# Loading the modulation weights by channel block, and moving loads and casts, in an eight-core conv/gMLP layer

## The edit

1. `w_ada` for shift and scale is laid out by output channel block on the host (`w_mod`): one load of 1 MB now brings all that one block of 128 channels needs. VectorE forms the products with `c` for both shift and scale (eight operations of 256 elements for each block, in two partial sums), TensorE sums over partitions and adds the two, and shift and scale of the block are ready on their own. TensorE no longer multiplies `c` with the shift half.
2. ScalarE scales tile 0's x by its root and writes all eight blocks of tile 0's `hT`; VectorE did both the scaling and half of the blocks.
3. The weights of the first tile are loaded and cast in rows of 512 columns (256 KB), interleaved with the loads of `w_mod`. TensorE works through gate 0-3 between the channel blocks, then gate 4-7, val 0-3, the transposes of tile 1, val 4-7.
4. Tile 2 is prepared as bf16 rows (`FIRST_ROWS` 3 to 2). The broadcast of shift and scale and x of tile 3 are asked for earlier, gate weights have six buffers for two, and the small jobs for Cb and gate move back by up to a tile.
5. The late casts: first pass five, with one in tile 7, to six, with two in tile 6; second pass six to seven; third pass three to one.

```diff
-P1_CASTS = {1: 1, 2: 1, 3: 1, 4: 1, 7: 1}
-P2_CASTS = (0, 1, 2, 3, 4, 5)
-P3_CASTS = 3
-FIRST_ROWS = 3
+P1_CASTS = {1: 1, 2: 1, 3: 1, 4: 1, 6: 2}
+P2_CASTS = (0, 1, 2, 3, 4, 5, 6)
+P3_CASTS = 1
+FIRST_ROWS = 2
...
+            jobs = {}
+            transposes(0, 0)
+            for kc in range(8):
+                columns(kc)
+                if kc > 0:
+                    weight_row("gate", 0, kc - 1, jobs)
+                if kc + 1 < 8:
+                    transposes(0, kc + 1)
+            weight_row("gate", 0, 7, jobs)
+            for kc in range(8):
+                weight_row("gate", 1, kc, jobs)
...
+            for kc in range(8):
+                weight_row("val", 0, kc, jobs)
             for kc in range(8):
                 transposes(1, kc)
+            for kc in range(8):
+                weight_row("val", 1, kc, jobs)
...
+            def ada(kc, half):
                 on.wait_ge("ld_ada%d" % kc, 16)
+                if kc > 1:
+                    on.wait_ge("pe_mod", kc - 1)
+                for rb in range(4 * half, 4 * half + 4):
+                    part = acc[2 * (kc % 2) + rb % 2]
+                    src = ada_st[kc][:, rb, :, :]
+                    if rb < 2:
+                        dve.tensor_scalar(out=part[:, :, :], in0=src, scalar1=col(C_C, rb), scalar2=None,
                                           op0=ALU.mult).then_inc(sem["dve_ada"], 1)
                     else:
+                        on.wait_ge("dve_ada", 8 * kc + rb - 1)
+                        dve.scalar_tensor_tensor(out=part[:, :, :], in0=src, scalar=col(C_C, rb),
+                                                 in1=part[:, :, :], op0=ALU.mult,
                                                  op1=ALU.add).then_inc(sem["dve_ada"], 1)
...
+            for u in range(4):
+                load_x(0, u)
             for kc in range(8):
+                load_ada(kc)
+                load_row(kc)
+            for n in range(8, 16):
+                load_row(n)
             for u in range(4):
                 load_x(1, u)
+            for n in range(16, 32):
+                load_row(n)
             for u in range(4):
                 load_x(2, u)
+            on.wait_ge("st_mod", 16)
+            for k, dst in ((0, a_bc), (1, shift_bc)):
+                sp.dma_start(out=dst.ap(), in_=scr_mod[k:k + 1, :].to_broadcast([128, D])).then_inc(sem["ld_mod"], 16)
+            for u in range(4):
+                load_x(3, u)
```

More of the change, by code:

```diff
@@ L101, in pe_order @@
 def pe_order():
-    o = [("row", 0, 0), ("row", 0, 1)] + [("tr", 0, k) for k in range(6)]
-    o += [("mod", 0, 0), ("tr", 0, 6), ("tr", 0, 7)]
+    o = []
     for i in range(NT):
-        if i == 2:
+        if i == 0:
+            o += [("gate", 0, j) for j in range(8)] + [("mod", 0, 5)] + [("val", 0, j) for j in range(4)]
+            o += [("tr", 1, k) for k in range(8)] + [("val", 0, j) for j in range(4, 8)]
+            continue
+        o += [("gate", i, j) for j in range(4)] + [("val", i, j) for j in range(4)]
+        if i == 3:
             o += [("mod", 0, 1), ("mod", 0, 2)]
@@ L109, in pe_order @@
             o += [("mod", 0, 3), ("mod", 0, 4)]
[L110 to L114, removed]
         o += [("gate", i, j) for j in range(4, 8)]
@@ L147 @@
 ORDER = pe_order()
-BANK = {job: n % 8 for n, job in enumerate(ORDER)}
+TURN = (0, 1, 2, 3, 4, 6, 5, 7)
+BANK = {job: TURN[n % 8] for n, job in enumerate(ORDER)}
 PREV = {job: (ORDER[n - 8] if n >= 8 else None) for n, job in enumerate(ORDER)}
-MOD_FREE = [("dve_mod", 2), ("dve_cb", 4), ("dve_cb", 8), ("dve_gate", 1), ("dve_gate", 2), ("act_row", 3)]
+BANK.update({("tr", 0, k): 4 + k % 2 for k in range(8)})
+BANK.update({("col", 0, k): 6 + k % 2 for k in range(8)})
+PREV.update({("tr", 0, k): (("tr", 0, k - 2) if k > 1 else None) for k in range(8)})
+PREV.update({("col", 0, k): (("col", 0, k - 2) if k > 1 else None) for k in range(8)})
+PREV.update({("gate", 0, 4): ("tr", 0, 6), ("gate", 0, 5): ("col", 0, 6), ("gate", 0, 6): ("tr", 0, 7),
+             ("gate", 0, 7): ("col", 0, 7)})
+MOD_FREE = [None, ("dve_cb", 4), ("dve_cb", 8), ("dve_gate", 1), ("dve_gate", 2), ("act_mod", 1)]
 def h_ready(i, kc):
-    if i == 0:
-        return ("act_hT" if kc % 2 == 0 else "dve_hT", kc // 2 + 1)
-    return ("act_hT", 4 + 8 * (i - 1) + kc + 1)
+    return ("act_hT", 8 * i + kc + 1)
 def freed_by(job):
     kind, i, n = job
+    if kind == "col":
+        return ("dve_mod", 2 * n + 2)
     if kind == "mod":
         return MOD_FREE[n]
-    if kind == "row":
-        return ("act_row", n + 1)
     if kind == "tr":
@@ L181, in build_nc @@
     x_d = dt_in("x", [S, D])
-    wada_d = dt_in("w_ada", [D, 3 * D])
+    wmod_d = dt_in("w_mod", [8, 128, 2048])
+    wada_d = dt_in("w_ada_gate", [D, D])
     bgate_d = dt_in("b_gate_row", [128, D])
@@ L213, in build_nc @@
         hT = at("hT", 0, [128, 8, 32, 128], BF16)
-        ada_st = [at("ada%d" % k, 8 * KB * k, [128, 2048], F32) for k in range(8)]
+        ada_st = [at("ada%d" % k, 8 * KB * k, [128, 8, 2, 128], F32) for k in range(8)]
         s_all = at("s", 64 * KB, [128, 8, 32, 128], BF16)
@@ L219, in build_nc @@
         gluw = [glu_all[:, k, :, :] for k in range(4)]
-        gate_f = [at("gate_f%d" % k, (112 + 4 * k) * KB, [128, 2, T], F32) for k in range(8)]
-        val_f = [at("val_f%d" % k, (144 + 4 * k + (8 if k > 3 else 0)) * KB, [128, 2, T], F32) for k in range(8)]
+        glu_f = [at("glu_f%d" % k, (128 + 2 * k) * KB, [128, T], F32) for k in range(16)]
         wb = [at("wb%d" % k, (128 + 8 * k) * KB, [128, 8, T], BF16) for k in range(4)]
@@ L225, in build_nc @@
         wo_f = [at("wo_f%d" % k, (128 + 4 * k) * KB, [128, 1024], F32) for k in range(2)]
-        gt_f = [at("gt_f%d" % k, (136 + 4 * k) * KB, [128, 1024], F32) for k in range(2)]
+        gt_f = [at("gt_f%d" % k, (136 + 4 * k) * KB, [128, 1024], F32) for k in range(6)]
         v32 = [at("v32_%d" % k, (136 + 4 * k) * KB, [128, 1024], F32) for k in range(2)]
@@ L234, in build_nc @@
         Rb = [at("R%d" % k, Z + 26 * KB + 2080 * k, [128, 4, NB + 2], BF16) for k in range(4)]
-        acc = at("acc", Z + 26 * KB, [128, 1024], F32)
-        srow = at("srow", Z + 30 * KB, [1, 1024], F32)
+        acc = [at("acc%d" % k, Z + (26 + k) * KB, [128, 2, 128], F32) for k in range(4)]
         yR = [at("yR%d" % k, Z + off * KB, [128, 4, NB], BF16) for k, off in enumerate((34.5, 36.5, 44.5, 46.5))]
@@ L268, in build_nc @@
         ones32 = at("ones32", F + 8 * KB + 1568, [128, 128], F32)
-        small = at("small", F + 8 * KB + 2080, [128, 88], F32)
-        identb = at("identb", F + 8 * KB + 2432, [128, 128], BF16)
-        mrow = at("mrow", F + 8 * KB + 2688, [16, 128], F32)
+        small = at("small", F + 8 * KB + 2080, [128, 96], F32)
+        identb = at("identb", F + 8 * KB + 2464, [128, 128], BF16)
+        mrow = at("mrow", F + 8 * KB + 2720, [16, 128], F32)
         eps_col = small[:, 3:4]
@@ L277, in build_nc @@
         rstd1 = [small[:, 39 + 16 * k:40 + 16 * k] for k in range(4)]
+        bsc1 = small[:, 88:96]
         nmr = [small[:, 1 + k:2 + k] for k in range(2)]
@@ L404, in channel_sums @@
                               stop=True).then_inc(sem["pe_stat"], 1)
-            rows = [take("row", 0, half) for half in range(2)]
             on.wait_ge("ld_const", 32)
[L409 to L413, removed]
-                    if kc == 7:
-                        last.then_inc(sem["pe_row"], 1)
@@ L417, in tensor_program @@
[L417 to L450, removed]
@@ L452, in tensor_program, with columns @@
-            first_tile("gate", 0)
+            on.wait_ge("dve_init", 1)
+            def columns(kc):
+                b = take("col", 0, kc)
+                on.wait_ge("dve_ada", 8 * kc + 8)
+                for k in range(2):
+                    pe.matmul(b[:, 2 * k:2 * k + 2], acc[2 * (kc % 2)][:, k, :], ones32[:, 0:2], start=True, stop=False)
+                    last = pe.matmul(b[:, 2 * k:2 * k + 2], acc[2 * (kc % 2) + 1][:, k, :], ones32[:, 0:2],
+                                     start=False, stop=True)
+                last.then_inc(sem["pe_mod"], 1)
@@ new lines, in weight_row @@
+            def weight_row(kind, half, kc, jobs):
+                name = 2 * half + (kind == "val")
+                on.wait_ge("pool_cast", 8 * (half if kind == "gate" else 2 + half) + kc + 1)
+                on.wait_ge(*h_ready(0, kc))
+                for j in range(4 * half, 4 * half + 4):
+                    if kc == 0:
+                        jobs[j] = take(kind, 0, j)
+                    last = pe.matmul(jobs[j][:, :], gluw[name][:, kc, (j % 4) * 128:(j % 4) * 128 + 128],
+                                     h_strip(0, kc), start=(kc == 0), stop=(kc == 7))
+                    if kc == 7:
+                        last.then_inc(sem["pe_" + kind], 1)
@@ L455, in tensor_program @@
-            first_tile("val", 8)
+            pe.transpose(out=b[0:16, 0:128], in_=small[:, 8:24], identity=ident32).then_inc(sem["pe_mod"], 1)
```

(85 more changed lines are left out.)

126 lines of the change are left out of this document (41 added, 85 removed).

## What the kernel has to compute

```python
def rmsnorm(x, g):
    return x * lax.rsqrt(jnp.mean(x * x, axis=-1, keepdims=True) + EPS) * g
# x (8, 4096, 1024) f32, c (8, 1024) f32; one layer, chunks of 128 positions
mod = c @ w_ada + b_ada                      # w_ada (1024, 3072)
shift, scale, gate = jnp.split(mod, 3, axis=-1)
h = rmsnorm(x, g_pre) * (1.0 + scale[:, None, :]) + shift[:, None, :]
p = h @ w_in                                 # w_in (1024, 8192): val, glu, za, u, v, zb, gA, gB
a = val * sigmoid(glu)
yA = silu(layernorm(causal_depthwise_conv31(a) + conv_b)) * silu(za) @ w_conv_out
s = tril(W_s) @ layernorm(gelu(v)) + b_s     # per head, inside chunks of 128
yB = (gelu(u) * s * silu(zb)) @ w_sgu_out
x = x + gate[:, None, :] * ((sigmoid(gA) * yA + sigmoid(gB) * yB) @ w_o)
return rmsnorm(x, g_final)
```

## Where the time went without the edit

| | |
|---|---|
| median of 3 runs | 1376.44 us (1376.24 to 1378.62) |
| the profiled execution, its own time | 1377.01 us |
| its span, slowest core / all cores | 1375.4 us / 1369.4 to 1375.4 us |
| mean granted TensorE clock, all cores | 0.990 to 0.993 |
| busy: TensorE, VectorE, ScalarE, GpSimd | 1332.6, 759.1, 587.9, 423.1 us |
| DMA | 270.04 MB, mean 196 GB/s |

### Profiler output for the unedited kernel

How to read it: one execution, slowest core, us unless ns; L and a number is a source line. 1 busy time by engine, 2 the same in 40 slices (tenths; PEclk the granted TensorE clock), 3 DMA queues, 4 the chain that set the end, 5 groups by cost and what they waited for, 6 DMA issues and landing times.

```text
span 1375.4 us, 21248 instructions; the slowest of 8 cores (1369.4 to 1375.4 us)
## 1 busy us (share of the span) xinstructions
PE 1332.6 (97%) x6631; PEld 633.6 (46%) x6631; DVE 759.1 (55%) x1205; ACT 587.9 (43%) x947; POOL 423.1 (31%) x360
## 2 busy tenths in 40 slices
PE   4999999999999997999999999999999999999997
PEld 0444444455666543444444444444444444444443
DVE  5167555434555564386277258347538627726834
ACT  0245444337777544245236135325424523613523
POOL 0415545817776042042033033013204203303301
PEclk9999999999999998999999999999999999999999
DMA  9997878667998787575476458368457546646733
GB/s 294 323 298 185 200 143 205 137 155 148 174 167 162 222 170 183 186 239 188 152 229 211 174 188 271 123 214 264 157 163 239 189 151 239 212 164 206 253 125 151
DMA packets 110267, 270.04 MB, mean 196 GB/s; under 512 B 6336, under 2 KB 74320, under 8 KB 92752
## 3 DMA queue, kind: packets, MB, share of 16 engines
q1 hardware_dynamic: 68144, 235.14, 51.6%
q0 software_dynamic: 16640, 16.78, 11.4%
q10 hardware_dynamic: 25376, 16.79, 4.0%
HBM read 249.79 MB, written 50.34 MB: 218 GB/s over the span
## 4 chain that ended last, share of the span: by engine, by line
PE 84%; SPq 5%; DMA 5%; DVE 3%; issue 2%; ACT 0%; POOL 0%; DVEq 0%; POOLq 0%; ACTq 0%
PE ps L360 49%; PE ps L368 8%; PE ps L493 8%; PE ps L535 7%; PE ps L393 7%; PE ps L503 3%; DMA sb_wb<-scr_w 2%; SPq L1448 2%; DMA sb_gfin<-gfin_bc 1%; SPq L1339 1%; DMA sb_ys<-scr_y 1%; SPq L1450 1%; PE ps L382 1%; PE ps L351 1%; DVE sb_small L812 1%
## 5 line engine op out<-in xcount | busy, mean ns | idle before, releaser
L360 PE MATMUL ps<-sb_hT,sb_wb 128*128 128x512 bf16 x2560 | 579.1, 380 | 8.2 <-DMA sb_wb<-scr_w 7.3
L360 PEld LDWEIGHTS ps<-sb_hT,sb_wb 128*128 128x128 bf16 x2560 | 250.7, 98 | 312.4 <-issue 14.0
L1311 POOL TENSOR_TENSOR sb_S<-sb_S,sb_sq 128x512 f32<-128x512 f32 x56 | 83.2, 1486 | 455.1 <-ACT sb_sq L694 450.4
L360 PE MATMUL ps<-sb_hT,sb_glu_all 128*128 128x512 bf16 x896 | 198.4, 379 | 0.9 <-ACT sb_hT L556 0.9
L1323 POOL TENSOR_TENSOR sb_t32a<-sb_ys,sb_meanB 128x512 f32<-128x512 bf16 x64 | 83.5, 1314 | 193.6 <-DVE sb_meanB L1043 104.3
L360 PEld LDWEIGHTS ps<-sb_hT,sb_glu_all 128*128 128x128 bf16 x896 | 86.8, 98 | 101.8 <-issue 2.8
L1139 DVE TENSOR_TENSOR sb_mbt<-ps,sb_sg 128x512 bf16<-128x512 f32 x64 | 44.3, 692 | 142.8 <-PE ps L368 140.2
L368 PE MATMUL ps<-sb_ys,sb_wb 128*128 128x512 bf16 x512 | 121.0, 379 | 0.0
L493 PE MATMUL ps<-sb_wb,sb_hT 128*128 128x512 bf16 x512 | 120.9, 379 | 0.0
L535 PE MATMUL ps<-sb_s,sb_wb 128*128 128x512 bf16 x512 | 120.9, 379 | 0.0
L763 ACT ACTIVATE sb_sg<-ps 128x512 bf16<-128x512 f32 x64 | 38.2, 597 | 178.7 <-PE ps L360 178.7
(11 more groups left out here) (124 smaller groups left out, 1484.6 us busy)
## 6 DMA issues: line engine op xcount, KB each, us to landing
sb_wb<-scr_w SPq DMA_DIRECT2D x128, 1024.0 KB, 7.2
sb_xn<-x SPq DMA_DIRECT2D x32, 512.0 KB, 17.1
sb_xf<-x SPq DMA_DIRECT2D x32, 512.0 KB, 10.8
out<-sb_xf SPq DMA_DIRECT2D x30, 512.0 KB, 3.6
scr_w<-w_in POOLq DMA_DIRECT2D x10, 1024.0 KB, 20.1
sb_ada<-w_ada SPq DMA_DIRECT2D x8, 1024.0 KB, 20.2
scr_a<-sb_aTs ACTq DMA_DIRECT2D x16, 512.0 KB, 15.3
sb_R<-scr_a SPq DMA_DIRECT2D x32, 256.0 KB, 7.1
```

What stands on the lines that cost most here:

```text
L360: last = pe.matmul(b[:, :], w[:, kc, (n % 4) * 128:(n % 4) * 128 + 128], h_strip(i, kc), start=(kc == 0), stop=(kc == 7))
L1311: pool.tensor_tensor(out=S2[:, :], in0=S2[:, :], in1=sq[j % 2][:, :], op=ALU.add).then_inc(sem["pool_s2"], 1)
```

## Expected

TensorE was taken to bound nearly everywhere, except the head, where loads bind, and the third pass's start. Gains 10 + 2 + 9 = 21 us, less some 2 us of small waits: 1376.4 - 19 = 1357 us, range 1349 to 1367.

## Measured

Run time stayed within half a per cent, up by 0.45%.

| | before | changed |
|---|---|---|
| median, first chip (8 executions each) | 1377.53 us | 1383.66 us |
| ratio to before, first chip | | 1.0045 [1.0024, 1.0066] |
| ratio to before, second chip | | 1.0040 [1.0024, 1.0056] |
| profiled execution: its time / its span | 1377.01 / 1375.4 us | 1378.42 / 1376.9 us |
| its spans over the eight cores | 1369.4 to 1375.4 us | 1359.3 to 1376.9 us |

The change made the kernel slower by 0.45%, where 1.4% faster was forecast. The profiled execution of the changed kernel is its fastest (1378.42 us, others up to 1387.66 us), so its waits tell where the time goes and not how much in all.

A forecast was written before the change was run, and what follows sets the result against it.

The forecast's parts named there:

- 10 us from the head: Start of the kernel: tile 1 begins near 74 to 75 us instead of 84.7 us, about 10 us gained.
- 2 us from tile 2 as bf16 rows: Head, tile 2: bf16 transposes take about half and the waits before them go, 2 us more if its rows are ready.
- 9 us from the third pass: Start of third pass: two of three casting DMAs ahead of a late weight piece are issued earlier, gaining 9 us.
- 2 us of small waits: No place named: new small waits from the change, some 2 us taken off the gain.
- Two casts in tile 6 and none in tile 7 meet no wait.: First pass: late casts placed as two in tile 6 and none in tile 7 meet no wait; no cost counted.
- 7 us of wait and 2 us of clock: Third pass, 520 to 530 us before: ending the late weight piece saves 7 us of TensorE waiting and 2 us of lowered clock.
- the forecast's own steps (48 + 21 + 3.7): Head: last block of hT near 48 us, then 96 matmuls in 21 us and transposes in 3.7 us before tile 1.
- the last block of the first tile was to be ready near 48 us: Head: VectorE is the limit, some 32 us of blocks from about 15 us on, last hT block ready near 48 us.
- just hold: Head, tile 2: its rows are ready by 95 us, which the 2 us gain there needs.
- the forecast way to the other side: Head: broadcast of shift and scale makes tile 2's rows 15 us late, late piece only moves; near 1381 us; slower 0.03.

## Looking back

### Why the prediction was wrong

The prediction was 1357 us (1349 to 1367), 19 us faster than before; measured was 1383.66 for 1377.53 us, 0.45% slower. Its sum was 10 us from the head, 2 us from tile 2 as bf16 rows, 9 us from the third pass, less 2 us. On the average core of the profiled executions the second pass began 6.7 us earlier, for 12 us forecast; it then took 176.9 us for 166.2 us, 10.7 us longer, for which the prediction had nothing but its 2 us of small waits; and the first stretch of the third pass took 106.5 us for 114.5 us, 8.0 us less, for 9 us forecast. On top of that the slowest core, which is the metric, moved away from the mean of the eight.

**The main cause, and the step that failed.** The prediction said "Two casts in tile 6 and none in tile 7 meet no wait." They met the largest one that is new. The late casts are DMAs that turn f32 weights into bf16, issued by GpSimd. Two of them were issued in tile 6, within 2 us of GpSimd's load of v's weights; together the three kept their queue at 71.7% of the sixteen DMA engines for 34 us (55.7% before, with one cast), and the stores of the GLU rows, through which the second pass's convolution gets its input, took a median of 25.4 us to land for 16.3 us. The store that mattered, of tile 7's first half, was issued 7 us earlier than before and took 11.64 us, and TensorE waited 4.0 to 9.5 us for the rows on every core, where no core had waited before. That these casts are the cause is shown by moving them. With six casts kept in the first pass, but in tiles 1 to 4, and nothing else touched, no core waited for the rows, and the kernel took 1377.39 us where the change as it was took 1388.17 us on the same chip (0.9966 and 1.0040 of the kernel before); the second pass of the average core took 168.6 us for 180.3 us. With the first pass's casts put back as before (none in tile 6, one more left for the third pass) the kernel took 1376.41 us for 1383.19 us of the kernel before on the same chip, ratio 0.9955; the wait at the start of the second pass was gone but for 0.3 us on one core, and all waits for such rows came to 1.2 us on the average core, against 7.1 and 8.3 us in the two profiles of the change. With only the new schedule of casts put into the kernel before, it took 1401.45 us, 1.3% slower, not all of it by this wait. The trace of before held a warning that was not followed: a median of 15.3 us to landing for these stores, and second-pass input that is nothing but these stores read back. TensorE had no wait there only because that store landed some 3 us after its issue, when the one cast ahead of it, landed 17.5 us after its issue, was through; in the changed kernel the two casts of tile 6 were still in flight, the later one for 47.0 us.

**A wait costs more than its length.** From 300 to 310 us the slowest core of the changed kernel had a granted clock of 0.81 and did 49 matmuls, the same core before 1.00 and 60; the mean of 0.81 lies between the two levels of 1.2 and 2.4 GHz. Its first six convolution matmuls after the wait of 9.17 us took 1.44 us, later sixes 0.82 us. That is about 2 us (0.19 of 10 us) on top of the 9 us. The two windows, changed and then before (us, busy of PE, PEld, DVE, ACT, POOL; clock; DMA share, GB/s):

```profile
300.00:310.00 10.00, 9.61 (x49) 5.37 (x50) 1.65 (x4) 4.89 (x10) 2.10 (x3) 0.81 0.39 113
```

```profile
300.00:310.00 10.00, 10.00 (x60) 5.71 (x59) 3.30 (x8) 8.00 (x17) 4.97 (x6) 1.00 0.52 147
```

**The third pass: mechanism right, size nearly so, and the gain given back ahead of it.** The forecast was that fewer casts at the third pass's start would end a late weight piece: 7 us of wait and 2 us of clock. The late piece went away: from 520 to 540 us TensorE is full in the changed kernel, and from the pass's first matmul to its first output product the average core needed 8.0 us less. With three casts there on the new head it took 114.4 us, with two 108.2 and 108.4 us, with one 106.5 us. The 7 us were read from one core, and all waits for pieces in the kernel before come to 5.9 us on the average core; the other 2 us are about what the prediction gave to the clock.

But one of the moved casts went to the seventh of the second pass's eight turns, 9 us ahead of the request for the third pass's first piece. With the two casts in tile 6 and none in that turn no core waited for this piece; with one there, in the two profiled executions of the changed kernel, most cores wait 1 to 3 us, and one or two of the eight 8.5 to 10.6 us. The metric is the slowest of eight cores, so it takes the rare one: in every run with that cast the slowest core lies 9 to 10 us above the mean of the eight, in those without it 5 to 7 us. That the wait for the first piece makes the whole of this difference is only argued: with only the first pass's casts put back, the profiled execution has no wait over 3.1 us for it, and its slowest core still lies 9.5 us above the mean on the average.

With the casts of before (none in that turn) the time was 0.9956, and with only the first pass's casts put back (one in that turn) 0.9955 of before, though the mean core of the latter was 3.5 us faster (1365.1 for 1368.7 us). With two casts in tile 6 as well, the cast in that turn moves the ratio from 0.9988 to 1.0040, two measurements on two chips. So on the new head neither part of the new schedule alone made the kernel slower than before (0.9988 and 0.9955); it took both, and why both together cost more than their sum is not settled.

**The head: right in direction, too large.** The prediction had tile 1 begin at 74 to 75 us for 84.7 us, 10 us won. It began at 82.7 us for 86.2 us on the average, 3.5 us won; by the second pass 6.7 us were won (289.0 for 295.7 us), so what lies between, the bf16 rows of tile 2 and the waits they removed, comes to about 3 us, as forecast or a little better; no run has them alone. With only the casts put back as before, the head with these rows gave 0.44%, 6 us. Two terms hold the 8 us that are missing from tile 1's start; they come to 10 us on the slowest core, as the forecast's own steps (48 + 21 + 3.7) end at 72.7 us and not at 74 to 75. First, the last block of the first tile was to be ready near 48 us and was ready near 55 us. The arithmetic of VectorE was sized right (64 products in 29.2 us, estimated 28), but it began at 17.1 and not at 15 us and stood 4.9 us waiting for blocks of w_ada and 2.1 us for TensorE's sums. Second, from there to tile 1 took 28.1 us and not 24.7: the first 36 matmuls took 9.40 us where 7.8 us are due, in a window with a mean clock of 0.83, and there were short waits of 0.29 us each after the transposes. The clause that tile 2's rows "just hold" was right, and the forecast way to the other side, the broadcast of shift and scale coming late, did not happen: the row transposes began at 103.80 us with no wait.

The Trainium skill, "DMA: Bandwidth & Descriptors", section on queues, rings and completion order, says that each DMA engine takes turns between the queues it has work for, one packet at a time. By that, a store is slowed by the packets of the other queues and not only by their bytes. The trace does not show the turns, but it shows what a packet of either queue costs, and that fits: from 250 to 284 us GpSimd's queue moved 2.40 MB with 71.7% of the engines, 0.16 us for a packet (0.717 x 16 x 34 us / 2370), and the store's queue 1.03 MB with 10.5%, 0.055 us for a packet. By bytes the two queues stand 2.3 to 1, by the engines' time 6.8 to 1.

### What to carry to other kernels

Before a background transfer is moved into a quiet stretch, look for the transfer whose landing the next stage needs, and keep the stretch from its issue to its landing clear: here two casts moved two and three tiles earlier no longer cost anything at the pass boundary, though GpSimd then stood up to 30.5 us ahead of issuing the last of them and its own rows came up to 15.8 us late, so every place has its price. Judge background DMA by the time its packets take on the engines and not by its megabytes. Where the metric is the slowest of several cores, read every wait on all of them: where it makes that core the slowest, a wait of 10 us on one core in eight costs as much as one on all.

### What the runs showed that was not expected

- The cores spread. With the change the eight cores of one execution lie between 1359.3 and 1376.9 us, before between 1369.4 and 1375.4 us, though all run the same program on the same sizes. The waits that differ most are those on DMA: 4.0 to 9.5 us for the same rows, 0 to 8.5 us for the same weight pieces.
- The casting DMAs were slow: on the slowest core the first of tile 6 took 37.6 us and the second 47.0 us to land, 1 MB each, and a packet of their queue took three times as long as a store's.
- VectorE and GpSimd slowed each other. GpSimd cast seven weight rows without a pause from 46.35 us, 0.70 us each, for 0.61 us alone at 52.49 us. VectorE's pair of products took 1.31 us in it, 0.62 us at 39.49 us, and the pair of products with an addition 1.57 us, 0.87 us at 35.97 us. Timeline of the changed kernel, core 5:

```profile
35.97 0.87 DVE L848 SCALAR_TENSOR_TENSOR sb_acc<-sb_ada,sb_cols,sb_acc 128x256 f32<-128x256 f32 x2
...
39.49 0.62 DVE L844 TENSOR_SCALAR sb_acc<-sb_ada,sb_cols 128x256 f32<-128x256 f32 x2 [0.64 <-DMA sb_ada<-w_mod]
...
46.35 4.92 POOL L1216 CAST sb_glu_all<-sb_glu_f 128x512 bf16<-128x512 f32 x7 [2.34 <-DMA sb_glu_f<-w_in]
47.25 1.31 DVE L844 TENSOR_SCALAR sb_acc<-sb_ada,sb_cols 128x256 f32<-128x256 f32 x2
48.48 1.57 DVE L848 SCALAR_TENSOR_TENSOR sb_acc<-sb_ada,sb_cols,sb_acc 128x256 f32<-128x256 f32 x2
```

  The Trainium skill, "SBUF — State Buffer", section "SBUF: two separate sides", says that the two engines share a port pair, which a VectorE operation with two SBUF inputs or in a two-port mode and a GpSimd operation take in turn: the one that starts first holds it for its whole instruction while the other is blocked. The 1.57 for 0.87 us of the operation with two inputs agrees; whether the one of 1.31 for 0.62 us ran in a two-port mode no row shows.
- The same four transposes took 1.06 to 1.09 us between 19 and 34 us and 0.60 us at 36.47 us, with the granted clock shown as 1.00 from 10 to 40 us. TensorE worked in short pieces there, with waits between; the clock's row alone did not tell that it was slow.
